# An encoder layer on eight cores: each 1 MB weight unit stored in HBM as two 512 KB blocks

## The diff under test

The host stores each unit as [2 pieces][128 partitions][1024 float32] instead of [128 partitions][2 x 1024 float32]. The one DMA of a unit still fills the same 128 rows of 8 KB in SBUF, but reads each row as two runs of 4 KB that lie 512 KB apart in HBM. Units, order, buffers, semaphores and all compute instructions are as before.

```diff
                 else:
-                    sp.dma_start(raw[b][:].rearrange("p s c -> p (s c)"), w[item[1]]).then_inc(raw_landed[b], 16)
+                    sp.dma_start(raw[b][:], w[item[1]].rearrange("s p c -> p s c")).then_inc(raw_landed[b], 16)
...
         units[n] = part.reshape(-1, P, part.shape[1]).transpose(1, 0, 2).reshape(P, UNIT)
-    return units
+    return np.ascontiguousarray(units.reshape(NU, P, 2, PIECE).transpose(0, 2, 1, 3))
```

## The program it belongs to

```python
h = rmsnorm(x, norm1)
proj = h @ w_in                    # columns for pool, conv, q, k, v, indexer, gates
a, bconv, c = pool(...), short_conv(...), sparse_attention(...)      # top 128 of 512 keys
merged = sigmoid(g0) * (a @ w_pool_out) + sigmoid(g1) * (bconv @ w_conv_out) + sigmoid(g2) * (c @ w_attn_out)
x = x + merged @ w_o
h2 = rmsnorm(x, norm2)
x = x + square(relu(h2 @ w_ff1)) @ w_ff2      # D_FF = 8192
```

## Baseline

| | |
|---|---|
| time before, median of 3 (lowest to highest) | 913.85 us (911.79 to 915.09) |
| time of the profiled execution | 922.29 us |
| span in its profile, slowest core (all cores) | 920.5 us (911.5 to 920.5) |
| TensorE busy, weight loads beside it | 697.2 us (76%), 318.7 us (35%) |
| VectorE, ScalarE busy | 179.0 us (19%), 154.4 us (17%) |
| HBM read, mean rate over the span | 271.61 MB, 296 GB/s |
| granted TensorE clock, mean of each core | 0.974 to 0.990 |

### Its profile

One profiled execution on the slowest core, in us unless ns is written; L12 is line 12 of the kernel. 1 busy time (PEld: TensorE's weight loads), 2 busy tenths in 40 slices (PEclk: granted clock), 3 DMA queues, 4 the chain that ended last, 5 costly groups with the idle time before them and its releaser, 6 DMA issues.

```text
span 920.5 us, 7123 instructions; the slowest of 8 cores (911.5 to 920.5 us)
## 1 busy us (share of the span) xinstructions
PE 697.2 (76%) x3056; PEld 318.7 (35%) x3056; DVE 179.0 (19%) x242; ACT 154.4 (17%) x205; POOL 12.8 (1%) x20
## 2 busy tenths in 40 slices
PE   3299888899999999999676666666666656665666
PEld 0166466465656555565121111111111111111111
DVE  3932467943131312230010000000000000000000
ACT  5502553231232423130000000000000000000000
POOL 0000000400000000000000000000000000000000
PEclk8599899999999999999999999999999999999999
DMA  9967446769899888988999999999999999999995
GB/s 275 326 198 244 166 153 230 233 195 298 285 298 296 292 284 294 298 293 258 336 338 337 333 339 337 341 329 334 337 338 336 338 340 337 335 343 334 339 336 194
DMA packets 37902, 272.59 MB, mean 296 GB/s; under 512 B 4208, under 2 KB 4336, under 8 KB 4976
## 3 DMA queue, kind: packets, MB, share of 16 engines
q1 hardware_dynamic: 37872, 272.15, 89.2%
HBM read 271.61 MB, written 0.52 MB: 296 GB/s over the span
## 4 chain that ended last, share of the span: by engine, by line
DMA 55%; PE 38%; DVE 4%; ACT 1%; issue 1%; SPq 0%; ACTq 0%; DVEq 0%
DMA raw<-w 53%; PE banks L686 12%; PE banks L703 7%; PE banks L704 7%; PE banks L705 7%; DMA raw<-xT 2%; PE banks L664 2%; DVE w_lo L980 2%; DVE work L1052 1%; DVE st L1050 1%; DVE all_sq L968 0%; PE banks L571 0%; ACT w_hi L763 0%; PE banks L584 0%; PE banks L606 0%
## 5 line engine op out<-in xcount | busy, mean ns | idle before, releaser
L686 PE MATMUL banks<-raw,f_st 128*64 128x512 f32 x512 | 125.5, 611 | 73.5 <-DMA raw<-w 73.5
L686 PE MATMUL banks<-raw,h2T 128*64 128x512 f32 x512 | 124.0, 604 | 73.9 <-DMA raw<-w 73.9
L703 PE MATMUL banks<-all_hi,w_hi 128*128 128x512 f32 x272 | 109.1, 401 | 21.7 <-DVE w_lo L980 21.7
L686 PE MATMUL banks<-raw,own 128*64 128x512 f32 x512 | 120.8, 611 | 5.4 <-DMA raw<-w 5.4
L704 PE MATMUL banks<-all_lo,w_hi 128*128 128x512 f32 x272 | 107.5, 395 | 0.0
L705 PE MATMUL banks<-all_hi,w_lo 128*128 128x512 f32 x272 | 107.1, 394 | 0.0
L980 DVE TENSOR_TENSOR w_lo<-raw,w_hi 128x1024 fp32r<-128x1024 f32 x58 | 70.6, 1247 | 109.8 <-ACT w_hi L763 109.6
L686 PEld LDWEIGHTS banks<-raw,f_st 128*64 128x64 f32 x512 | 32.8, 137 | 164.7 <-DMA raw<-w 95.2
L686 PEld LDWEIGHTS banks<-raw,h2T 128*64 128x64 f32 x512 | 32.4, 136 | 160.3 <-DMA raw<-w 88.7
L763 ACT ACTIVATE w_hi<-raw 128x1024 fp32r<-128x1024 f32 x58 | 59.4, 1052 | 70.3 <-PE banks L705 38.1
L703 PEld LDWEIGHTS banks<-all_hi,w_hi 128*128 128x128 f32 x272 | 51.9, 191 | 44.8 <-DVE w_lo L980 19.2
(11 more groups left out here) (177 smaller groups left out, 360.8 us busy)
## 6 DMA issues: line engine op xcount, KB each, us to landing
raw<-w SPq DMA_DIRECT2D x253, 1024.0 KB, 33.1
raw<-xT SPq DMA_DIRECT2D x4, 1024.0 KB, 16.6
cst<-cst SPq DMA_DIRECT2D x1, 849.0 KB, 23.3
h_own<-xoT SPq DMA_DIRECT2D x1, 640.0 KB, 5.5
x_res<-xres SPq DMA_DIRECT2D x1, 512.0 KB, 12.9
out<-y SPq DMA_DIRECT2D x2, 256.0 KB, 15.4
cst<-cst SPq DMA_DIRECT2D x1, 72.0 KB, 2.0
```

What stands on the lines that cost most here:

```text
L686: mm = pe.matmul(acc_bank(name)[T * half:T * half + T, :], stationary(name, k), raw_of(("unit", u))[:, s, S * half:S * half + S], start=k ...
L703: pe.matmul(o, wh, all_hi[:, k, :], start=first, stop=False)
```

## Measured

Slower: a run takes 1.1% more time than it did.

| | before | changed |
|---|---|---|
| median of five runs, us (lowest to highest) | 914.01 (911.79 to 915.16) | 926.31 (921.39 to 926.68, and one of 981.34) |
| ratio without the run of 981.34 us, 95% interval | | 1.0112 [1.0091, 1.0132] |

The changed kernel is about 1.1%, 10 us, slower. The medians stand 12 us apart because one run of the changed kernel was in a slow state (981 us, four cores at a granted clock of 0.80 to 0.82) and shifts its median; the ratio leaves it out.

A forecast was written before the change was run, and what follows sets the result against it. The prediction took the weight stream to bound the kernel from about 430 us on; 913.85 us plus 3.5 us for extra packets at 3 ns of fixed cost gave 917 us, range 908 to 938.

The forecast's parts named there:

- What bounds the kernel: From about 430 us on: the weight stream bounds the kernel, 16 DMA engines always busy at 337 GB/s, compute unchanged.
- the fixed cost of a packet: From 430 us on: 3 ns assumed per packet, paid for 1,170 extra packets on an engine, so 3.5 us.
- The sum's other term: From 430 us on: the 475 us hold about 146 units, 1,170 extra packets on an engine.
- The rival with 20 ns a packet: Stream-bound part: 20 ns of each packet fixed, 24 us lost, about 938 us; chance of slower 0.43.
- The gain from spreading the reads: Stream-bound part: runs 512 KB apart spread reads better over memory, gaining 1% over 475 us, 909 us; chance of faster 0.20.
- The depth of the queue: Weight stream: each unit still lands whole some 34 us after its issue, which the ring of 14 buffers covers.

## Review

### Why the prediction held in direction and had the loss too small

**Main cause.** The kernel became 1.1% slower (ratio 1.0112, interval 1.0091 to 1.0132, about 10 us) because each packet of a DMA engine has a fixed cost of 9 ns, and from about 450 us on the kernel's time is the time of these packets. The most common times of packets of 8, 4 and 2 KB were 309, 159 and 84 ns, which is 9 ns and 36.6 ns for each KB. In profiles from one chip the mean for 8 KB of data went from 383 ns in one packet to 390 and 391 ns in two and 408 ns in four. That is where most of the loss lies: an engine moves 8 packets of 8 KB for each MB, so 7 to 8 ns more for each make 8 to 9 us over the last 139 MB, and 8.7 us were seen between these traces (9.8 us with the two 4 KB runs of a row side by side).

**It is the number of packets, not their place.** With 4 KB runs only 256 bytes apart instead of 512 KB the kernel took 1.0129 (1.0108 to 1.0151) of the time before, at the same 334 GB/s. With runs of 2 KB it took 1.0342 (1.0314 to 1.0370) at 318 GB/s.

**What bounds the kernel.** The forecast took the stretch from 430 us on as bound by the weight stream, with all 16 DMA engines busy, and the compute as unchanged. This held: in 450 to 900 us the DMA share of the slowest core stayed at 0.99 to 1.00 before and after, TensorE was busy for 92 to 99 of each 150 us, and from 430 us on it waited for the landing of a unit 147 times in both kernels.

**The step that failed: the fixed cost of a packet.** The forecast assumed 3 ns for it, on the ground that no row shown told the fixed part, and got 3.5 us, so 917 us. With 9 ns the same sum gives 10.5 us, about 924 us. Two things in the trace of the kernel before would have told it: the most common 8 KB packet took 309 ns, and the 4-byte semaphore writes, which carry nearly no bytes, took 9 ns each. The sum's other term was close: it took 146 units for the bound stretch, and the packet records hold about 152 MB from 430 us on. That the measured time lies in the forecast's range is no merit of this step, as the range's upper end came from a rival that put 20 ns on a packet, and no row supported 3 or 20.

The Trainium skill ("DMA: Bandwidth & Descriptors", section "Why small descriptors are slow (HBM only)") states a fixed overhead of about 3 cycles for each packet and calls joining descriptors worth it only up to 256 bytes. This trace agrees that a packet has a fixed part, and that it is small against 4 KB: 9 of 159 ns. As an estimate with that section's beats of 32 bytes, 300 ns for the 256 beats of 8 KB make 1.17 ns a beat, so the 9 ns are nearly 8 beats, more than 3 cycles if a cycle is a beat. The measurement decides.

**Why the 9 ns were paid nearly in full.** Some packets take far longer than the most common time, so the mean of 8 KB packets is 383 to 386 ns and not 309; what they wait for is not shown. One could expect the extra 9 ns to vanish in that wait. They did not: on one chip 7 and 8 of 9 ns were paid for one more packet, and 25 of 27 ns for three more. The first profiles of the two kernels alone would give 4 of 9 ns, but the one of the kernel before is of an execution of 922 us, 8 us over its median. What stands above the most common time stayed about the same for each 8 KB: 74 to 77 ns in one packet, 72 to 73 ns in two, 72 ns in four. So smaller packets did not wait more in sum, and the wait came on top of the fixed cost. Why the two do not overlap is not shown by any run.

**The rival with 20 ns a packet** (about 938 us) put the loss at 24 us, over twice what was measured. **The gain from spreading the reads** (909 us) did not come: 4 KB runs side by side and far apart brought the same 334 GB/s.

**The depth of the queue.** The forecast said that each unit lands some 34 us after its issue and that 14 buffers cover this. It missed that the landing time would change: it fell to 22.8 us. This cost nothing: with 8 buffers and 8 KB packets a unit also lands after 22.8 us, and the kernel took 0.9994 (0.9981 to 1.0007) of the time.

**What stays open.** How much of the loss lies before the bound stretch is known only roughly. In the profiles from one chip the first 120 MB (to about 475 us) took 1.4 us longer in the changed kernel and 2.9 us with the 4 KB runs side by side, and this with the 8.7 and 9.8 us behind it comes near the timed 9.5 and 12.0 us. But two profiles of the kernel before differ there by 2 us as well, so these are not more than hints.

### What to carry to other kernels

Where the DMA engines are busy all the time, price a change of layout by its packets: extra packets on one engine, times the 9 ns that the 4-byte packets of the trace show, nearly undiminished even where many packets take longer than the most common time. Here halving 8 KB rows cost about 2% of such a stretch and halving again 4% more. For 4 KB runs it made no difference whether they lay 256 bytes or 512 KB apart. Where the stream had slack, in the first 120 MB, it cost little (1 to 3 us for 4 KB runs, 5 us for 2 KB runs, in single profiles). For differences of 1% look at more than one profile of a kernel: the two of the kernel before showed 337 and 340 GB/s in the same stretch, which is half of the effect in question.

### What the runs showed of the hardware that was not expected

- The fixed and the byte part of a packet add without a remainder in the most common times: 9 + 300, 9 + 150, 9 + 75 ns, and 9 ns for 4 bytes. 8 KB in 300 ns are 27.3 GB/s for an engine, of which 21 GB/s were reached with all 8 cores streaming (340 GB/s for 16 engines).
- The number of units that stand in the queue falls with smaller packets: time to landing over time per unit is 33.8/3.08 = 11 units at 8 KB, 22.8/3.14 = 7.3 at 4 KB and 17.4/3.3 = 5.3 at 2 KB, with 14 buffers in each. With 14 buffers the instruction that issues a unit's DMA on SyncE itself took a median of 2.7, 2.9 and 3.0 us (500 to 900 us), with 8 buffers and 8 KB always 0.33 us. So with 14 buffers the issue was held up at the queue, and not only by missing free buffers. What sets the number of units in it was not tried; it cost nothing here.
